# One 2 MB expert load, issued as six loads of 8 rows and one of 80

### What does this kernel compute?

```python
def expert_block(args):
    xb, e = args
    hgu = xb @ w_gate_up[e] + b_gate_up[e]
    h_gate, h_up = jnp.split(hgu, 2, axis=-1)
    h_gate = jnp.minimum(h_gate, SWIGLU_LIMIT)
    h_up = jnp.clip(h_up, -SWIGLU_LIMIT, SWIGLU_LIMIT)
    act = h_gate * jax.nn.sigmoid(SWIGLU_ALPHA * h_gate) * (h_up + 1.0)
    return act @ w_down[e] + b_down[e]
```

### What does the change do?

The second half of four 6 (`i == 6 and half`, 128 rows of 16 KB) is issued by a new function: six loads of 8 rows, for rows 0 to 47, and one of 80 rows, for rows 48 to 127. The count of loads for this four goes from 2 to 8.

```diff
+EIGHTS = 6
...
-            return 4 if i in (2, 3) else 2 if i in (4, 5, 6) else 0 if i == KEPT else 1
+            return 4 if i in (2, 3) else 2 + EIGHTS if i == 6 else 2 if i in (4, 5) else 0 if i == KEPT else 1
...
+            def uneven_pair(i, e, half):
+
+                b = (i - 1) // 3
+                of, q = ((w_dn, 0), (w_gu, 1), (w_gu, 0))[i % 3]
+                to = place_at(4 * (i % 4) + 2 * half, 2)
+                src = expert_src(e + (b + 1 if i % 3 == 2 else b), of, q)[:, half * 4 * D:(half + 1) * 4 * D]
+                for r in range(EIGHTS):
+                    sp.dma_start(to[8 * r:8 * r + 8, :], src[8 * r:8 * r + 8, :]).then_inc(e_in[i % 4], 16)
+                sp.dma_start(to[8 * EIGHTS:P, :], src[8 * EIGHTS:P, :]).then_inc(e_in[i % 4], 16)
...
                 for half in range(2):
                     sp.wait_ge(w_used, used(i - 4) - 2 + 2 * half)
-                    pair_of_four(i, 0, half)
+                    (uneven_pair if i == 6 and half else pair_of_four)(i, 0, half)
```

### What does the profiler show before the change?

The page is one execution under the profiler, slowest core; times in us unless marked ns, Lnnn a source line. Parts: engine busy times, 40 slices in busy tenths (PEclk is TensorE's granted clock), DMA queues, the critical chain, the costliest instruction groups (busy, mean ns, idle before and its releaser), DMA issues.

```text
span 1297.5 us, 21249 instructions
## 1 busy us (share of the span) xinstructions
PE 1252.0 (96%) x8627; PEld 709.1 (55%) x8627; DVE 579.4 (45%) x1120; ACT 293.2 (23%) x524; POOL 14.2 (1%) x38
## 2 busy tenths in 40 slices
PE   9999999999999999999999999999999999999996
PEld 8999999999983343334433333333333333343332
DVE  5898999986955232322322222232222222232231
ACT  5444444445641010111101110011001010011011
POOL 1000000000000000000000000000000000000000
PEclk9999999999999999999999999999999999999999
DMA  9553453355799999999999999999999999999995
GB/s 356 196 189 136 165 182 139 139 187 207 266 407 423 427 430 429 433 429 431 430 429 432 429 432 432 432 431 431 433 429 432 433 432 431 430 433 425 427 429 223
DMA packets 29097, 467.47 MB, mean 360 GB/s; under 512 B 4442, under 2 KB 5386, under 8 KB 6652
## 3 DMA queue, kind: packets, MB, share of 16 engines
q1 hardware_dynamic: 29051, 466.82, 86.2%
HBM read 465.17 MB, written 1.64 MB: 360 GB/s over the span
## 4 chain that ended last, share of the span: by engine, by line
PE 66%; DMA 31%; DVE 2%; issue 0%; ACT 0%; DVEq 0%; SPq 0%; POOL 0%; POOLq 0%
PE pb L914 19%; PE pb L646 18%; PE pb L941 10%; DMA work<-in_w_gate_up 9%; DMA split_w<-in_w_gate_up 7%; DMA work<-in_w_down 4%; DMA late_w<-in_w_down 4%; DMA split_w<-in_w_down 4%; PE pb L971 3%; DMA late_w<-in_w_gate_up 2%; PE pb L864 2%; PE pb L807 2%; PE pb L587 1%; PE pb L733 1%; PE pb L735 1%; PE pb L734 1%
## 5 line engine op out<-in xcount | busy, mean ns | idle before, releaser
L1811 DVE TENSOR_SCALAR work<-pb 64x512 f32<-64x512 f32 x64 | 43.7, 683 | 522.0 <-PE pb L921 520.9
L914 PE MATMUL pb<-work,ubuf 128*64 128x512 f32 x1024 | 230.9, 604 | 14.2 <-DMA work<-in_w_gate_up 14.2
L646 PE MATMUL pb<-parts,whi 128*128 128x272 f32 (+1 forms) x1248 | 204.1, 285 | 0.0
L646 PEld LDWEIGHTS pb<-parts,whi 128*128 128x128 f32 x1248 | 172.4, 188 | 2.8 <-issue 2.8
L914 PEld LDWEIGHTS pb<-work,ubuf 128*64 128x64 f32 x1024 | 74.8, 139 | 158.2 <-issue 145.4
L1333 DVE TENSOR_TENSOR wlo<-work,whi 128x1024 fp32r<-128x1024 f32 x104 | 126.5, 1223 | 31.0 <-ACT whi L1074 30.2
L1074 ACT ACTIVATE whi<-work 128x1024 fp32r<-128x1024 f32 x104 | 109.9, 1061 | 107.2 <-PE pb L646 84.4
L914 PE MATMUL pb<-split_w,ubuf 128*64 128x512 f32 x544 | 119.9, 593 | 6.6 <-DMA split_w<-in_w_gate_up 6.6
L646 PE MATMUL pb<-parts,wlo 128*128 128x272 f32 (+1 forms) x624 | 126.1, 283 | 0.0
L941 PE MATMUL pb<-work,ubuf 128*64 128x512 f32 x544 | 123.6, 596 | 0.7 <-DMA work<-in_w_down 0.2
L914 PE MATMUL pb<-late_w,ubuf 128*64 128x512 f32 x480 | 107.5, 601 | 8.0 <-DMA late_w<-in_w_gate_up 8.0
(11 more groups left out here) (272 smaller groups left out, 1232.4 us busy)
## 6 DMA issues: line engine op xcount, KB each, us to landing
work<-in_w_gate_up SPq DMA_DIRECT2D x27, 4096.0 KB, 29.7
late_w<-in_w_gate_up SPq DMA_DIRECT2D x14, 4096.0 KB, 30.5
work<-in_w_down SPq DMA_DIRECT2D x13, 4096.0 KB, 29.0
split_w<-in_w_gate_up SPq DMA_DIRECT2D x13, 4096.0 KB, 30.8
work<-in_w_in SPq DMA_DIRECT2D x39, 1024.0 KB, 4.8
late_w<-in_w_down SPq DMA_DIRECT2D x6, 4096.0 KB, 27.3
split_w<-in_w_down SPq DMA_DIRECT2D x6, 4096.0 KB, 29.1
work<-in_w_gate_up SPq DMA_DIRECT2D x10, 2048.0 KB, 20.9
```

The source lines that it names most:

```text
L646: ins = pe.matmul(pb[:, bank + j, 0:TALL - t0], w[:, x, k * UNIT + j * P:k * UNIT + (j + 1) * P], of, start=first and w is whi and of is x ...
L914: ins = pe.matmul(pb[u * SLOTS:(u + 1) * SLOTS, bank, :], xT[:, 2 * i + k, :], w[:, k, u * HID:(u + 1) * HID], start=(i == 0 and k == 0), ...
L1811: dve.tensor_scalar(hg, pb[0:SLOTS, 4 + s, :], LIMIT, None, ALU.min).then_inc(min_rdy, 1)
```

### What were the times without the change?

| what | value |
|---|---|
| time, median of 3 runs | 1298.67 us (1296.86 to 1299.17) |
| span of the profiled execution | 1297.5 us |
| time listed apart for the profiled execution | none |
| TensorE busy | 1252.0 us, 96% |
| VectorE busy | 579.4 us, 45% |
| ScalarE busy | 293.2 us, 23% |
| chain that ended last | TensorE 66%, DMA 31% |
| DMA traffic | 467.47 MB, mean 360 GB/s |
| median time to landing of a 4 MB load | 27.3 to 30.8 us by group |

### What did the forecast say?

Saturated DMA engines at about 430 GB/s bound the kernel, so bytes per engine set the end; a 0.72 chance of 1297.0 us against 1300.5 us otherwise led to 1297.1 us, range 1295.2 to 1299.9.

### Did it help?

Slower: a run takes 0.84% more time than it did.

| | before | after |
|---|---|---|
| time, median | 1298.92 us (1296.86 to 1300.3, 4 runs) | 1309.95 us (1307.96 to 1311.22, 4 runs) |
| ratio after / before | | 1.0084, 95% interval 1.0072 to 1.0095 |
| span of the profiled execution | 1297.5 us | 1309.5 us |
| HBM read | 465.17 MB | 465.17 MB |

The kernel became 11.0 us slower, with the same bytes and the same work on every engine. First the page after: the traffic in 40 slices of 32.7 us.

What follows compares the result with a forecast made beforehand.

Steps and rivals of the forecast that it cites:

- the stage is one saturated stream: From about 400 to 1275 us expert weights keep sixteen DMA engines busy at about 430 GB/s; bytes per engine set the end.
- the extra issues cost nothing: At the changed load, the six extra issues find a full queue; when a load is issued does not set the end.
- an 8-row load goes to eight engines, the same eight each time: In the changed load, eight engines carry 6 + 5 = 11 rows of 16 KB and the others 5, instead of eight each.
- a row of 16 KB takes 0.61 us in the new loads as in the old: Row price from 430 GB/s over sixteen engines; one half finishes 3 x 0.61 = 1.83 us later, the other 1.83 us earlier.
- good case: At the tail, the relieved half is the late one; the end comes about 1.7 us earlier, 1297.0 us; chance 0.72.
- bad case: At the tail, the eight loaded engines are the late ones already; the end comes 1.83 us later, at 1300.5 us.
- one half of the engines is late at the end: At the tail, about half the engines are done near 1278 us, the rest near 1281.5, a gap of about 3.5 us.
- levelling gives 1.7 us: If the gap closes, the last landings, TensorE's waits on them and the end come about 1.7 us earlier.
- the relieved half: The engines that carry 5 rows of the changed load instead of eight, and so finish 1.83 us earlier.

### Why was the prediction wrong?

The forecast was 1297.1 us, within 0.2% of before; the kernel took 1309.95 us. The main cause of the 11.0 us: loads of only some of the 128 on-chip rows make several DMA engines write into the same part of the on-chip memory at once, and that part takes less than the engines can send. That it is the written side, and the place of the rows there, the runs show: with the written rows of the six small loads spread the loss was 5.2 us, with the read rows spread 9.3 us; loads of 64 rows, each in one half, moved at 214 GB/s, 64 rows across the middle at 442. The queue was full before and behind, so what was lost in the dip came off the end. From 400 to 440 us the traffic fell from 427 to 315 GB/s, worth 40 x (1 - 315/427) = 10.5 us. Over the variants the same sum follows the measured time to within 1.6 us:

| the 2 MB come as | GB/s, 400 to 440 us | worth, us | slower than before by, us |
|---|---|---|---|
| one load of 128 rows (before) | 427 | 0 | 0 |
| 6 x 8 neighbouring rows and 80 (the change) | 315 | 10.5 | 11.0 |
| the same, every sixth row read, neighbours written | 311 | 10.9 | 9.3 |
| the same, every sixth row written, neighbours read | 366 | 5.7 | 5.2 |
| the same, every sixth row read and written | 369 | 5.4 | 4.9 |
| 48 and 80 rows | 363 | 6.0 | 4.8 |
| 64 and 64 rows | 369 | 5.4 | 4.3 |
| 64 rows across the middle, twice 32 | 399 | 2.6 | 2.9 |

The Trainium skill explains the pattern: "SBUF — State Buffer", section "Door 1: The DMA port swizzle (why `[64,N]` ≈ `[32,N]`)", says that DMA bandwidth depends on how many of 16 ports the rows reach, four neighbouring rows going to one port, and that rows 0 to 63 reach no more than eight of them, for which it gives about 218 GB/s. The traces agree: 214 GB/s while two loads of 64 rows ran, each in its half, and 430 with all rows. By the same section eight neighbouring rows reach two ports, and eight rows six apart from 0 reach seven; the traces agree with that order, 143 GB/s and 210 GB/s from 420 to 425 us, though other rows were on their way at the same time.

Point by point:

- That the stage is one saturated stream and that bytes and rate set its end: right. The measured loss is the loss of the stream in one dip of some 18 us, from 418 to 436 us.
- That the extra issues cost nothing: right. SyncE issued the seven loads within 2.3 us, from 413.51 to 415.85 us, while the traffic was still at 423 to 426 GB/s; the dip began at 418 us.
- That an 8-row load goes to eight engines, the same eight each time: right, 48 more small packets for six more loads. Followed from packet to packet, the trace has eight engines with six rows of the 8-row loads and then five of the 80-row load, 11 in all, and eight with the five alone, as reckoned. By the Trainium skill, "DMA: Bandwidth & Descriptors", section "Why a DMA increments its semaphore by 16 and not by 1", a load takes the largest number of engines, up to 16, that divides its rows, which gives eight here too. Which eight they are no run here shows.
- That a row of 16 KB takes 0.61 us in the new loads as in the old: this is the step that failed. The price came from 430 GB/s over sixteen engines, a rate that the trace shows only for loads of all 128 rows. With eight neighbouring rows to a load a packet took 1.95 us. The prediction moved rows between engines at a fixed price and asked only which half of the engines got more, so its good case (1297.0 us), its bad case (1300.5 us) and its range (1295.2 to 1299.9 us) all left out that the price depends on the rows that are written together.
- That one half of the engines is late at the end and that the eight 8-row engines are the other half, so that levelling gives 1.7 us: the halves came as hoped, the gain did not. The tail of the DMA lost its stretch near one half (its share falls 0.87, 0.67, 0.18), so the relieved half seems to have been the late one; no row had said which half it was, and that guess was luck. But TensorE's wait before the last down weights went only from 1.06 us on the DMA to 0.85 us on ScalarE, whose work was next in line: 0.2 us there. The sum had not asked what releases TensorE when the DMA no longer does. Nor does the table show a gain: the kernels with uneven shares lie no further below their sums than those with even ones.

What stays open: of the 4.9 us that remain with spread 8-row loads, how much is the 80-row load's own crowding and how much comes from engines that are out of step and meet in the same rows during the next load. After the change both stand side by side: from 431 to 433 us eight engines still moved 16 KB packets of the 80-row load, at about 1.2 us in place of 0.61, and eight already moved 32 KB packets of the next load, which has all 128 rows, at 2.4 us in place of 1.22. The run with 48 and 80 rows shares evenly and costs 4.8 us, but its 48-row load is slow as well, so it doesn't part the two. Nor is it shown which rows the eight engines without 8-row loads wrote from 418 to 428 us, and so why they were as slow as the others. What the uneven shares would give at full rate was not tried.

### What carries over to other kernels?

In a stage where the DMA engines never idle, price a load by the rate of a load of that very shape, not by the mean rate of the stream: the same 2 MB cost 4.3 us more as two loads of 64 rows and 11.0 us more as six of 8 neighbours and one of 80. Cut a large load along its columns, so that each piece still writes all 128 rows, as the two halves did before the change (427 GB/s). Choosing rows that lie apart helps in part: rows six apart gave back about 6 of the 11.0 us. A dip that TensorE doesn't feel when it happens still comes off the end if there is no idle time behind it to make it up.

### What did the hardware show?

- The DMA share stayed at 0.94 to 1.10 while the traffic fell to 143 GB/s: a busy DMA engine may be one whose packets wait, and only bytes per time shows it.
- All sixteen engines were slowed together, to 1.95 us for a packet, the eight that had no 8-row load too.
- The read side had no visible part in it: reading every sixth row and writing neighbours left the traffic at 311 GB/s, against 315 with neighbours on both sides.
